# A Mamba-2 stage: diagonal products token-major in banks of their own, one state bank, gate slices inside the state chain, the prelude one unit earlier

## The chip, the cores and the metric

The kernel runs on one core of a Trainium2 chip. The metric is the device time of an execution in microseconds (us). The profile is one execution of its own, taken by the hardware profiler.

## What is computed

The reference is three blocks in a row over 512 tokens of width 1024, in float32. The first block holds a bidirectional Mamba-2 mixer (and a long convolution beside it); the change lies there. Cut to that part:

```
def ssd_scan(xs, dt, a, bm, cm, h0):          # once forward, once on flipped tokens
    cum = cumsum(dts * a, within a chunk of 128)
    decay = exp(where(lower, cum_q - cum_k, -inf))
    cb = einsum('bcqgn,bckgn->bcgqk', C, B)
    y_diag = einsum('bcgrqk,bckgrp->bcqgrp', cb * decay, xdt)        # xdt = x * dt
    states = einsum('bcqgn,bcqgr,bcqgrp->bcgrpn', B, decay_to_end, xdt)
    h_in = scan(h -> h * chunk_decay + states)     # 4 chunks, starts from the context's state
    y_off = einsum('bcqgn,bcgrpn,bcqgr->bcqgrp', C, h_in, exp(cum))
    return y_diag + y_off

y = y_f + flip(y_b) + ssm_d * xs
y = rmsnorm(y * silu(z)) @ w_ssm_out ; gates sigmoid(h @ w_gate)
```

There are 32 heads of 64 in 8 groups of 4, a state of 128, and 4 chunks of 128 tokens.

## The kernel before

The program is a row of stages that share one large SBUF buffer (`arena`) and end in a barrier: `front_blocks` (norm, modulation, input projections, both convolutions), `ssd_stage` (the recurrence), and then the later blocks, which the change doesn't touch. Activations lie transposed, features on partitions and 512 tokens along the row ("turned" means transposed by TensorE through PSUM).

**Weights.** `Flow` streams weights for projections: each job is 1024x128 weights in one of 4 ring slots (a 512 KB DMA by SyncE), and each weight is split in two: `split_high` on ScalarE (L1163) writes the rounded copy, `split_low` on VectorE (L1171) the rest. `multiply` on TensorE (L1199) then does 8 x 3 matmuls of 512 columns into a PSUM bank. Its argument `ks` restricts it to some of the 8 slices of the contraction, so a job can be interleaved with other work. A split waits for its buffer's last reader, two jobs back. The order of all of this on each engine is the order of the code; semaphores join the engines.

**`ssd_stage`.** For each group g of 4 heads (8 in all), the engines run these programs:

- TensorE: turns the group's tokens, B and context (L426), `cb` = B C (L449), z job 0, the context's state (L456), z job 1, then the three step products (L463, each 2 matmuls of 256 columns, in banks of their own), the diagonal products (L471), one slice of the gate job, the off products (L478), four slices, the y sums turned and added into the diagonal's banks (L484), three slices.
- VectorE: masks `cb` twice (L558), multiplies 8 decays with it (the "mixes", L564, between them the low split of z job 1), copies the context's state (L567, L568), and steps the state over the chunks (L574 decays it, L578 and L579 add the step product; behind step 0 the low split of the gate job). Per chunk it multiplies the off products with `exp(cum)` (L589) and sums the directions (L591). Then D x (L595), silu(z) (L600), low split of the next z job.
- ScalarE: copies the turned banks (L502), high split of z job 1, the sigmoid gate of group g-1 (L492), `first_z` (copies z 0, high split of the gate job), then the 8 segments of group g+1 (4 Relu L509 and an Exp L512 each, which wait for the row of `cum` that SyncE loads, L383), with `second_z` (copies z 1, high split of the next z job) between them, and Silu of z (L543).
- GpSimd: four long products of x with `dt` and the decays (L415, L418), two short ones for the context (L410).
- SyncE: loads row k of group g+1 once mix k of group g is done, since it goes where the mix was read from; it loads `c_g` for the next group after the off products.

```
for c in range(CH):                                   # L466, diagonal products
    for d in range(2):
        for r in range(R):
            b, half = divmod(r, 2)
            rows = slice(half * SSM_P, (half + 1) * SSM_P)
            ins = pe.matmul(turn[b][rows, c * P:(c + 1) * P], xdt[d][:, c, ...], mix[:, d * R + r, c, :], ...)
```

The second argument of a matmul is the stationary operand, the third the moving one. Float32 matmuls outside `Flow` are two records each in the profile.

**The prelude.** The sums over `dt` that the recurrence needs are made in `Front.tensor`, between the units of its projections. The last units are `dt`, then `c` 0 to 7, then weights of the modulation (`ada`). `turn_steps` (L249) stands behind `c` 1 and waits for the steps, whose last piece is L1711 on VectorE; `sum_steps` (L262 to L268) stands behind `c` 3, `sum_rows` (L282) behind `c` 6. VectorE's and ScalarE's parts (`take_steps`, `take_sums`, `decays`, `take_rows`, `store_rows`) are placed in the same units' turns.

## Time and profile before

| | |
|---|---|
| median of 3 runs | 3870.55 us (3869.74 to 3870.78) |
| profiled execution | 3869.74 us, span 3868.0 us |
| mean granted clock of TensorE | 0.984 of full speed |
| TensorE busy | 3692.1 us (95%) |
| VectorE, ScalarE, GpSimd busy | 56%, 39%, 13% |
| front stage, up to 467.5 us | TensorE busy 428.85 |
| Mamba stage, 467.5 to 764.0 us | TensorE busy 274.79, VectorE 222.32, ScalarE 211.82, GpSimd 90.13 |
| the rest, 764.0 to 3868.0 us | unchanged by the diff |

TensorE sets the pace in all stages. An engine's busy time is that of its records; TensorE's matmuls are pipelined, so each record is longer than the distance to the next, and distances of starts are what the time is made of. The idle time before a row, with its releaser, stands in brackets behind it. Times are from the span's start.

### The profile page before, as it was taken

Reading aid. Unit: us, or ns where it says so; the run is one execution under the profiler, and the core shown is the slowest. Engines: PE = TensorE matmul, PEld = TensorE weight load, DVE = VectorE, ACT = ScalarE, POOL = GpSimd, SP = SyncE. Lnnn points to the kernel's source line nnn. Section 1 sums busy time; section 2 is a strip of 40 time slices with the busy share of each in tenths; the row PEclk is TensorE's granted clock in tenths of the full one; section 3 lists DMA queues with packets and bytes.
Section 4 is the critical chain, followed back from the end, with each engine's and each line's share of the span. In section 5 each row is a group of like instructions: output and inputs, shape, how many; then the busy total and the mean of one; then the engine's idle time right before and its main releaser. Section 6 shows DMA issues by size and latency. Waiting matters only on the chain. (4 is left out here: it accounts for less than half of the span.)

```text
span 3868.0 us, 47570 instructions
## 1 busy us (share of the span) xinstructions
PE 3692.1 (95%) x19097; PEld 3052.6 (79%) x19097; DVE 2174.7 (56%) x2873; ACT 1518.5 (39%) x2395; POOL 488.8 (13%) x409
## 2 busy tenths in 40 slices
PE   8899899899999999999989989999999999998999
PEld 6788678788788888877778867888887888786887
DVE  5999478765534454445854665344435554447743
ACT  5464487543323332222622233222353332245322
POOL 3573023200000000010221200000000000044000
PEclk9999999999999999999999999999999999999999
DMA  5234544333233333333300023333332333330332
GB/s 190 80 118 133 191 141 124 95 107 95 81 96 98 95 96 95 96 97 88 106 15 0 0 89 102 96 95 95 97 88 72 98 96 95 89 114 28 98 95 85
DMA packets 597229, 364.40 MB, mean 94 GB/s; under 512 B 16775, under 2 KB 578775, under 8 KB 596519
## 3 DMA queue, kind: packets, MB, share of 16 engines
q1 hardware_dynamic: 592439, 349.91, 30.6%
q10 hardware_dynamic: 4592, 11.73, 0.8%
q8 instruction: 138, 2.26, 0.2%
q14 instruction: 60, 0.49, 0.0%
HBM read 345.70 MB, written 15.89 MB: 93 GB/s over the span
## 5 line engine op out<-in xcount | busy, mean ns | idle before, releaser
L1199 PE MATMUL later_bank<-arena 128*128 128x512 f32 (+1 forms) x6792 | 1442.0, 374 | 24.4 <-DVE arena L1171 19.9
L1199 PEld LDWEIGHTS later_bank<-arena 128*128 128x128 f32 x6792 | 1198.9, 189 | 262.9 <-DVE arena L1171 32.7
L1163 ACT ACTIVATE arena<-arena 128x1024 fp32r<-128x1024 f32 (+2 forms) x550 | 570.5, 1037 | 1614.7 <-PE later_bank L1199 777.3
L1199 PE MATMUL middle_bank<-arena 128*128 128x512 f32 x4944 | 1142.6, 392 | 22.4 <-DVE arena L1171 14.7
L1199 PEld LDWEIGHTS middle_bank<-arena 128*128 128x128 f32 x4944 | 927.9, 188 | 238.6 <-DVE arena L1171 24.3
L1171 DVE TENSOR_TENSOR arena<-arena 128x1024 fp32r<-128x1024 f32 (+2 forms) x550 | 683.0, 1242 | 585.6 <-ACT arena L1163 583.9
L1199 PE MATMUL front_bank<-arena 128*128 128x512 f32 (+3 forms) x1776 | 354.2, 360 | 19.1 <-DVE arena L1171 14.7
L1199 PEld LDWEIGHTS front_bank<-arena 128*128 128x128 f32 (+1 forms) x1776 | 295.7, 191 | 72.3 <-DVE arena L1171 16.9
L1370 POOL TENSOR_TENSOR arena<-arena 128x512 f32<-128x512 f32 x120 | 178.1, 1484 | 145.0 <-ACT arena L1615 128.3
L1199 PE MATMUL ssd_bank<-arena 128*128 128x512 f32 x576 | 147.4, 408 | 5.3 <-DVE arena L1171 5.3
L1761 DVE SCALAR_TENSOR_TENSOR arena<-arena,columns 128x512 f32<-128x512 f32 x120 | 132.5, 1159 | 4.3
L1199 PEld LDWEIGHTS ssd_bank<-arena 128*128 128x128 f32 x576 | 109.4, 193 | 29.5 <-DVE arena L1171 5.9
L1738 DVE SCALAR_TENSOR_TENSOR arena<-front_bank,columns,arena 128x510 f32<-128x510 f32 (+1 forms) x224 | 126.4, 624 | 2.7 <-ACT arena L1546 1.7
L2981 POOL MEMSET arena<- 128x512 f32 x1 | 0.5, 527 | 981.9 <-PE middle_bank L1199 981.9
L509 ACT ACTIVATE arena<-arena 128x128 f32<-128x128 f32 x256 | 81.3, 388 | 15.4 <-DMA arena<-scratch_cum 15.3
L1615 ACT ACTIVATE arena<-arena,columns 128x512 f32<-128x512 f32 x120 | 78.6, 719 | 4.3 <-POOLq L1371 3.0
L564 DVE TENSOR_TENSOR arena<-arena 128x512 f32<-128x512 f32 x64 | 75.1, 1229 | 2.2 <-ACT arena L512 2.0
L2390 POOL TENSOR_SCALAR arena<-arena,small 128x128 f32<-128x128 f32 (+3 forms) x64 | 68.6, 1086 | 48.7 <-DVE small L2563 48.7
L2379 POOL MEMSET arena<- 16x512 f32 x1 | 0.5, 514 | 566.5 <-PE later_bank L1199 566.5
L2288 DVE TENSOR_TENSOR arena<-later_bank,arena 128x512 f32<-128x512 f32 x32 | 22.1, 692 | 78.4 <-PE later_bank L1199 78.4
L1028 DVE TENSOR_TENSOR arena<-arena,branch_bank 128x512 f32<-128x512 f32 x72 | 47.8, 683 | 31.2 <-PE branch_bank L881 20.9
L2252 ACT ACTIVATE arena<-arena 128x512 f32<-128x512 f32 x32 | 20.2, 632 | 111.7 <-DVEq L2283 111.7
(469 smaller groups left out, 3481.1 us busy)
## 6 DMA issues: line engine op xcount, KB each, us to landing
arena<-in_w_in SPq DMA_DIRECT2D x114, 512.0 KB, 3.8
arena<-in_ffn_w_gate SPq DMA_DIRECT2D x76, 512.0 KB, 3.7
arena<-in_ffn_w_up SPq DMA_DIRECT2D x76, 512.0 KB, 3.7
arena<-in_w_mlp SPq DMA_DIRECT2D x64, 512.0 KB, 3.9
arena<-in_w_ada SPq DMA_DIRECT2D x48, 512.0 KB, 5.1
arena<-in_ffn_w_down SPq DMA_DIRECT2D x48, 512.0 KB, 3.8
arena<-scratch_cum SPq DMA_DIRECT2D x64, 256.0 KB, 5.5
arena<-in_gm_w_in SPq DMA_DIRECT2D x32, 512.0 KB, 3.9
```

The source lines that it names most:

```text
L509: ins = act.activation(seg[:, k, c, :], seg[:, k, c, :], ACT.Relu, scale=-1.0, bias=cum[:, c, h:h + 1])
L564: dve.tensor_tensor(mix[:, k, :, :], seg[:, k, :, :], cbm[k // R], ALU.mult).then_inc(mixes, 1)
L1028: dve.tensor_tensor(dst, dst, heads(bank[x]), ALU.add).then_inc(t_added, 1)
L1163: act.activation(self.high[q % self.AHEAD][:, 0:kb * cols], self.raw[g % RING][:, 0:kb * cols], ACT.Copy).then_inc(self.high_done, 1)
L1171: dve.tensor_tensor(self.low[g % RING][:, 0:kb * cols], self.raw[g % RING][:, 0:kb * cols], self.high[q % self.AHEAD][:, 0:kb * cols].bitc ...
L1199: ins = pe.matmul(out, still, moving, start=first and n_pass == 0, stop=last and n_pass == 2)
L1370: order.then(pool.tensor_tensor(self.u[:, b, :], self.u[:, b, :], self.prod[:, m % self.PRODUCTS, :], ALU.add))
L1615: act.activation(self.prod[:, p % self.PRODUCTS, :].rearrange("p (s t) -> p s t", s=NSEG), tap, ACT.Copy, scale=column(core, "conv_dw_w", ...
L1738: ins = dve.scalar_tensor_tensor(dst, src, w, dst, ALU.mult, ALU.add)
L1761: ins = dve.scalar_tensor_tensor(out, tap, w, out, ALU.mult, ALU.add)
L2288: dve.tensor_tensor(self.whole[:, n, :], flow.bank(up, n), self.whole[:, n, :], ALU.mult).then_inc(flow.emptied["dve"], 1)
L2390: pool.tensor_scalar(buf, buf, self.rden[:, m % NJ:m % NJ + 1], None, ALU.mult).then_inc(self.normed, 1)
```

## The change

The diagonal products swap operands: `mix` becomes stationary and `xdt` (64 columns per head) streams, so the result is token-major, in banks of its own (`diag_banks`), interleaved with the off products chunk by chunk. VectorE adds it to the y sum with one more addition per chunk, and the y sums are turned by plain transposes. The context's state and the three step products share one bank (`state_bank`), so each product waits for VectorE's addition before it; one slice of the gate job stands behind each, the fourth ahead of the last chunk's transposes, and the last four behind them. On ScalarE `first_z` moves behind segment 1 of the next group, and the first two high splits ahead of group 0's bank copies. On VectorE the low split of z job 1 moves ahead of the masks, that of the gate job ahead of the state's copies. In the front stage each step of the prelude moves one unit earlier, and `take_rows` behind that unit's short convolution.

```diff
@@ -343,8 +343,8 @@
-    turn, cb_bank, side_banks, context_bank = banks[0:2], banks[2], banks[3:5], banks[5]
-    step_banks, off_banks = (banks[6], banks[7], cb_bank), (context_bank, banks[6], banks[7], cb_bank)
+    turn, cb_bank, side_banks, state_bank, off_bank, diag_bank = banks[0:2], banks[2], banks[3:5], banks[5], banks[6], banks[7]
+    off_banks, diag_banks = (off_bank, state_bank), (diag_bank, cb_bank)
@@ -356,12 +356,10 @@
-    diag_done, off_done, ys, y_turned, y_used, z_silu, outs = (sem(n) for n in (
-        "diagonal_products", "off_products", "y_sums", "y_turned", "y_used", "z_silu", "group_out"))
+    y_done, ys, y_turned, y_used, z_silu, outs = (sem(n) for n in ("y_products", "y_sums", "y_turned", "y_used", "z_silu", "group_out"))
...
-    GATE_EARLY, GATE_LATE = 1, 5
@@ -398,7 +396,7 @@
-                sp.wait_ge(off_done, 4 * g)
+                sp.wait_ge(y_done, 8 * g)
@@ -409,8 +407,7 @@
-                    pool.wait_ge(diag_done, g)
-                    pool.wait_ge(ys, 4 * g)
+                    pool.wait_ge(y_done, 8 * g)
@@ -453,37 +450,38 @@
-                        ins = pe.matmul(context_bank[:, d * W:(d + 1) * W], bc_tm[:, c, :], xcend[d][:, c, :], start=c == 0, stop=c == CCH - 1)
+                        ins = pe.matmul(state_bank[:, d * W:(d + 1) * W], bc_tm[:, c, :], xcend[d][:, c, :], start=c == 0, stop=c == CCH - 1)
...
                 for j in range(CH - 1):
+                    pe.wait_ge(states, 4 * g + j + 1)
...
-                        ins = pe.matmul(step_banks[j][:, d * W:(d + 1) * W], b_tm[:, c, :], xend[d][:, c, :], start=True, stop=True)
+                        ins = pe.matmul(state_bank[:, d * W:(d + 1) * W], b_tm[:, c, :], xend[d][:, c, :], start=True, stop=True)
...
+                    flow.multiply(pe, gate_jobs[g], ks=[j])
+                pe.wait_ge(states, 4 * g + 4)
                 pe.wait_ge(mixes, 8 * g + 8)
                 for c in range(CH):
+                    if c >= 2:
+                        pe.wait_ge(ys, 4 * g + c - 1)
...
-                        for r in range(R):
-                            b, half = divmod(r, 2)
-                            rows = slice(half * SSM_P, (half + 1) * SSM_P)
-                            ins = pe.matmul(turn[b][rows, c * P:(c + 1) * P], xdt[d][:, c, r * SSM_P:(r + 1) * SSM_P], mix[:, d * R + r, c, :],
-                                            start=c == 0 and d == 0, stop=False)
-                ins.then_inc(diag_done, 1)
-                flow.multiply(pe, gate_jobs[g], ks=range(GATE_EARLY))
-                pe.wait_ge(states, 4 * g + 4)
+                        ins = pe.matmul(off_banks[c % 2][:, d * W:(d + 1) * W], c_g[:, c * P:(c + 1) * P], state[d][:, c, :], start=True, stop=True)
+                    ins.then_inc(y_done, 1)
+                    for r in range(R):
+                        f = slice(r * SSM_P, (r + 1) * SSM_P)
+                        for d in range(2):
+                            ins = pe.matmul(diag_banks[c % 2][:, f], mix[:, d * R + r, c, :], xdt[d][:, c, f], start=d == 0, stop=d == 1)
+                    ins.then_inc(y_done, 1)
                 for c in range(CH):
-                    for d in range(2):
-                        ins = pe.matmul(off_banks[c][:, d * W:(d + 1) * W], c_g[:, c * P:(c + 1) * P], state[d][:, c, :], start=True, stop=True)
-                    ins.then_inc(off_done, 1)
-                flow.multiply(pe, gate_jobs[g], ks=range(GATE_EARLY, GATE_LATE))
-                for c in range(CH):
+                    if c == CH - 1:
+                        flow.multiply(pe, gate_jobs[g], ks=[CH - 1])
...
-                        ins = pe.matmul(turn[b][:, c * P:(c + 1) * P], y_tm[:, c, b * P:(b + 1) * P], core.ident[:], start=False, stop=c == CH - 1)
+                        ins = pe.transpose(turn[b][:, c * P:(c + 1) * P], y_tm[:, c, b * P:(b + 1) * P], core.ident[:])
                 ins.then_inc(y_turned, 1)
-                flow.multiply(pe, gate_jobs[g], ks=range(GATE_LATE, DB))
+                flow.multiply(pe, gate_jobs[g], ks=range(CH, DB))
@@ -521,15 +519,14 @@
+            flow.split_high(act, 0)
+            flow.split_high(act, 1)
             for g in range(G):
...
                     gate(g - 1)
-                    first_z(g)
...
-                    flow.split_high(act, 0)
-                    flow.split_high(act, 1)
                     for k in range(2 * R):
@@ -537,6 +534,8 @@
+                    if g and k == 1:
+                        first_z(g)
@@ -552,20 +551,20 @@
             for g in range(G):
+                flow.split_low(dve, 3 * g + 1)
...
                 for k in range(2 * R):
-                    if k == 1:
-                        flow.split_low(dve, 3 * g + 1)
                     dve.wait_ge(exps, 8 * g + k + 1)
...
+                flow.split_low(dve, 3 * g + 2)
                 dve.wait_ge(context_weighted, 2 * g + 2)
                 dve.wait_ge(state_done, 4 * g + 1)
-                order.tick(dve.tensor_copy(state[0][:, 0, :], context_bank[:, 0:W]))
-                order.tick(dve.tensor_copy(state[1][:, CH - 1, :], context_bank[:, W:2 * W]))
+                order.tick(dve.tensor_copy(state[0][:, 0, :], state_bank[:, 0:W]))
+                order.tick(dve.tensor_copy(state[1][:, CH - 1, :], state_bank[:, W:2 * W]))
@@ -575,20 +574,21 @@
-                    order.tick(dve.tensor_tensor(state[0][:, j + 1, :], off[:, 0, :], step_banks[j][:, 0:W], ALU.add))
-                    order.tick(dve.tensor_tensor(state[1][:, CH - 2 - j, :], off[:, 1, :], step_banks[j][:, W:2 * W], ALU.add))
+                    order.tick(dve.tensor_tensor(state[0][:, j + 1, :], off[:, 0, :], state_bank[:, 0:W], ALU.add))
+                    order.tick(dve.tensor_tensor(state[1][:, CH - 2 - j, :], off[:, 1, :], state_bank[:, W:2 * W], ALU.add))
...
-                    if j == 0:
-                        flow.split_low(dve, 3 * g + 2)
                 for c in range(CH):
-                    dve.wait_ge(off_done, 4 * g + c + 1)
+                    dve.wait_ge(y_done, 8 * g + 2 * c + 1)
...
-                    order.then(dve.tensor_tensor(by_head(off), off_banks[c][:, :].rearrange("p (d r x) -> p d r x", d=2, r=R),
+                    order.then(dve.tensor_tensor(by_head(off), off_banks[c % 2][:, :].rearrange("p (d r x) -> p d r x", d=2, r=R),
...
-                    dve.tensor_tensor(y_tm[:, c, :], off[:, 0, :], off[:, 1, :], ALU.add).then_inc(ys, 1)
+                    mark = order.tick(dve.tensor_tensor(y_tm[:, c, :], off[:, 0, :], off[:, 1, :], ALU.add))
+                    dve.wait_ge(y_done, 8 * g + 2 * c + 2)
+                    order.wait(mark)
+                    dve.tensor_tensor(y_tm[:, c, :], y_tm[:, c, :], diag_banks[c % 2][:, 0:W], ALU.add).then_inc(ys, 1)
@@ -1420,12 +1420,12 @@
-            if kind == "c" and i == 1:
+            if kind == "c" and i == 0:
...
-            if kind == "c" and i == 3:
+            if kind == "c" and i == 2:
...
-            if kind == "c" and i == 6:
+            if kind == "c" and i == 5:
@@ -1553,9 +1553,9 @@
-            if kind == "c" and i == 4:
+            if kind == "c" and i == 3:
...
-            if kind == "c" and i == 7:
+            if kind == "c" and i == 6:
@@ -1699,8 +1699,6 @@
-            if kind == "c" and i == 7:
-                self.masks.take_rows(dve, self.ada_banks)
@@ -1709,10 +1707,12 @@
-            if kind == "c" and i == 2:
+            if kind == "c" and i == 1:
...
-            if kind == "c" and i == 4:
+            if kind == "c" and i == 3:
...
+            if kind == "c" and i == 6:
+                self.masks.take_rows(dve, self.ada_banks)
```

## Rows read from the trace of the kernel before

**Rows 1.** The page, part 1: busy time, share and instructions of each engine.

```profile
PE 3692.1 (95%) x19097; PEld 3052.6 (79%) x19097; DVE 2174.7 (56%) x2873; ACT 1518.5 (39%) x2395; POOL 488.8 (13%) x409
```

**Rows 2.** Timeline, TensorE, group 3: start, length, instructions, [idle before <-releaser].

```profile
597.00 5.80 PE L1199 MATMUL ssd_bank<-arena 128*128 128x512 f32 x24
602.65 2.75 PE L463 MATMUL ssd_bank<-arena 128*128 128x256 f32 x12
605.33 3.71 PE L471 MATMUL ssd_bank<-arena 128*64 128x128 f32 x64
608.97 0.96 PE L1199 MATMUL ssd_bank<-arena 128*128 128x512 f32 x3
611.47 3.72 PE L478 MATMUL ssd_bank<-arena 128*128 128x256 f32 x16 [1.54 <-DVEq L581]
614.84 3.10 PE L1199 MATMUL ssd_bank<-arena 128*128 128x512 f32 x12
...
621.63 1.03 PE L426 MATMUL ssd_bank<-ident,arena 128*128 128x128 f32 x8
```

**Rows 3.** Timelines of GpSimd, ScalarE, VectorE beside it, group 3.

```profile
591.34 4.22 POOL L415 TENSOR_TENSOR arena<-arena 128x1024 f32<-128x1024 f32 x2
595.52 5.19 POOL L418 TENSOR_TENSOR arena<-arena 128x1024 f32<-128x1024 f32 x2
...
589.58 1.05 ACT L1163 ACTIVATE arena<-arena 128x1024 fp32r<-128x1024 f32 x1
...
597.17 1.27 ACT L509 ACTIVATE arena<-arena 128x128 f32<-128x128 f32 x4
...
599.75 0.63 ACT L512 ACTIVATE arena<-arena 128x512 f32<-128x512 f32 x1
602.25 1.28 ACT L509 ACTIVATE arena<-arena 128x128 f32<-128x128 f32 x4 [1.87 <-DMA arena<-scratch_cum]
...
591.51 2.28 DVE L564 TENSOR_TENSOR arena<-arena 128x512 f32<-128x512 f32 x1
593.72 2.92 DVE L1171 TENSOR_TENSOR arena<-arena 128x1024 fp32r<-128x1024 f32 x1
596.56 7.71 DVE L564 TENSOR_TENSOR arena<-arena 128x512 f32<-128x512 f32 x7
...
604.20 0.41 DVE L567 COPY arena<-ssd_bank 128x256 f32<-128x256 f32 x1
...
606.85 1.23 DVE L1171 TENSOR_TENSOR arena<-arena 128x1024 fp32r<-128x1024 f32 x1
...
608.85 0.42 DVE L578 TENSOR_TENSOR arena<-arena,ssd_bank 128x256 f32<-128x256 f32 x1
...
609.75 0.76 DVE L574 TENSOR_TENSOR arena<-arena 128x256 f32<-128x256 f32 x2
```

**Rows 4.** Line 383, the loads of the cumulative rows, whole run.

```profile
DMA to landing us min/median/max: 3.0/5.5/7.8
```

**Rows 5.** Timeline, branch stage: matmuls of 64 and of 128 columns.

```profile
2024.26 2.00 PE L895 MATMUL branch_bank<-arena 128*128 128x64 f32 x16
...
2026.19 1.10 PE L898 MATMUL branch_bank<-arena 128*64 128x128 f32 x16
```

**Rows 6.** Timeline, TensorE: two idle times of over 2 us.

```profile
489.69 8.42 PE L1199 MATMUL ssd_bank<-arena 128*128 128x512 f32 x24 [3.42 <-DVE arena L1171]
...
2291.11 4.47 PE L1199 MATMUL later_bank<-arena 128*128 128x512 f32 x12 [2.31 <-DVE arena L1171]
```

**Rows 7.** Windows: us, busy (x) of each engine, granted clock, DMA share, GB/s.

```profile
2291.10:2293.00 1.90, 1.89 (x5) 1.50 (x6) 1.90 (x1) 0.00 (x0) 0.00 (x0) 0.50 0.02 7
```

**Rows 8.** Timeline, end of the front stage: the prelude.

```profile
405.81 0.61 DVE L1711 TENSOR_SCALAR arena<-arena,small 64x768 f32<-64x768 f32 x1
...
407.46 0.95 PE L249 MATMUL front_bank<-ident,arena 64*128 64x64 f32 x12
...
420.73 1.16 PE L262 MATMUL front_bank<-arena 128*128 128x128 f32 x8 [1.21 <-DVE arena L288]
```

## The prediction

> **What bounds the kernel now.** I read the page first: TensorE is busy for 95% of the span [rows 1], so an edit costs time where it lengthens TensorE's own work or makes it wait. The changed code is the Mamba stage (`ssd_stage`, eight groups) and the end of the front stage. I took the timeline of one steady group (g=3) on TensorE [rows 2], beside it those of VectorE, ScalarE and GpSimd [rows 3]. The reader is to see that TensorE waits in one place only between 597.00 and 621.63: 1.54 us before the off products. From the start of the step products (602.65) to the first transposes of the next group (621.63) it is 18.98 us. That stretch is what the change rewrites; I cost the new one and subtract.
>
> **Part 1, the diagonal products.** Before, `xdt` (64 columns) is stationary and `mix` streams 128 columns; heads of a pair write opposite halves of the partitions. Each matmul is two records, and 64 records take 605.33 to 608.97, 3.64 us, 57 ns each [rows 2]. After, `mix` (128x128) is stationary and 64 columns stream, all partitions written at once. That shape exists in the branch stage: 16 records take from 2024.26 to 2026.19, 121 ns each; without the tail of the last, about 116 [rows 5]. I take 118: 7.55 us a group, **+3.9**. The other bound is that 64 streamed columns cost 57 ns again, +0; the front's 64-row, 64-column transposes, 12 in 0.95 us [rows 8], stand nearest to that, but load half as many rows, so I go by the branch rows.
> The Trainium skill (TensorE: Matmul & The Clock Gate, "Back-to-back issue gap") puts an isolated matmul of up to 64 columns at about 60 cycles (25 ns); with two passes a record that is an estimate of 3.2 us a group, cheaper than now. The trace of this shape gives 121 ns and speaks against it.
>
> **Part 2, one state bank.** The three step products of a group now share one bank, so each waits until VectorE has added the one before, and the first waits until the context state is copied.
> *When is that copy made?* VectorE now does `split_low(3g+1)` ahead of the masks, and `split_low(3g+2)` between the mixes and the copy. The rows show VectorE taking turns with GpSimd: a mix submitted at 591.51 ends at 593.79, the split behind it at 596.64 after 2.92 us, and after GpSimd's last product (600.71) the mixes run at their own pace [rows 3]. New order: ScalarE's split ends at 590.63, VectorE's low split about 592.6, masks 593.9, mixes 0 to 3 take turns behind the four long GpSimd operations (ends about 595.1, 597.6, 600.1, 602.7), four more at 0.6 (the seven of 7.71 us less two turns of 2.3): 605.1, against 604.20 now [rows 3]. Then 1.2 for the split [rows 3] and 0.8 for two copies: 607.1. TensorE stands from 602.65 to 607.1: **4.45 us idle**.
> *Is ScalarE in time?* Its `split_high(3g+2)` now comes after segments 0 and 1 of group g+1, whose rows are loaded only after mixes 0 and 1 of g. Mix 1 of before ended about 598.95 and its segment began at 602.25 after waiting for the DMA [rows 3]: 3.3 us. So segment 0 runs from 598.4 with its table load (597.17 to 600.38 now) to 601.6, segment 1 (1.28 + 0.63) to 603.5, `keep_z` 0.6 like the other activations of 512 columns, split 1.05 [rows 3]: 605.1. Just in time, with no reserve.
> *The chain.* A step product is four records: 2.68/12 = 0.22 apart [rows 2], the last some 0.38 long (2.75 less eleven spacings), so VectorE adds 1.05 after their start; from its first add to its next operation 0.90 [rows 3]. 1.95 less the little that the next weight load overlaps, 1.91 a step, 5.73 for three, against 2.68 of pure products now. TensorE's own work in a step (0.9 and three gate matmuls of 0.22 each) is 1.55 and hides in it. Off products start at 607.1 + 5.7 = 612.8 (now 611.47).
>
> **Part 3, the rest of the group.** Off products 3.37 [rows 2] and diagonal products 7.55 now follow the chain: 10.9, to 623.7. A chunk takes 2.7; VectorE's work on one is three operations, each about as long as a mix (0.6 to 0.7) or less, so the 32 new adds (0.42 each, as the 256-column adds of the chain [rows 3]) and the waits on `ys` are covered and cost nothing; uncovered they would be 0.42 x 32 = 13 us. The last add lies behind twelve transposes and a gate slice. Twelve transposes 1.3 (eight take 1.03 with the tail [rows 2]), slice 0.65, four transposes 0.4, the last twelve gate matmuls 2.8: 5.15. The y sums' way through VectorE (`y_used`) is shorter than those 2.8, where now nine cover it. The load of `c_g` starts at 623.7, after the last diagonal products, and job 3g+3 behind it on SyncE's queue; `cb` of the next group needs it 8 us later, and landings take 3.0 to 7.8 us [rows 4], so nothing is late. GpSimd's wait is over long before.
> Sum: 4.45 + 5.73 + 10.9 + 5.15 = 26.2 against 18.98: **+7.2 us a group**, of which 3.9 are the diagonal products and 3.3 waiting.
> Group 0 differs: ScalarE's two weight splits (1.05 each) now precede its bank copies, but the 3.42 us wait of z job 1 [rows 6] goes away. I take +1 (0 to +3).
>
> **Part 4, the clock.** An idle of 2.31 us was followed by 12 matmuls in 4.47 us [rows 6], which the pace of 24 in 5.80 [rows 2] would do in about 3.0; the granted clock behind it was 0.50, 1.2 GHz [rows 7]. The 1.54 us of each group is followed by 16 records at full pace [rows 2]. In group 0 an idle of 3.42 was followed by 24 in 8.42, where the steady ones take 5.80 [rows 2, 6]. So the fall costs 1.5 to 2.6 us each time. The new 4.45 us idle is longer than each of these, and what follows is light, so part of the slow pace hides in the chain while it may last longer. I take 1.9 a group (bounds 0 and 3).
> The Trainium skill (TensorE: Matmul & The Clock Gate, "Why this matters for your kernels") wants no idle gaps above about 3 us; this trace already shows a fall at 2.31, and by either the new gap falls.
>
> **Part 5, the prelude.** `turn_steps` moves from behind c1 to behind c0, but needs the steps that VectorE finishes at 406.42 [rows 8]. Now it starts at 407.46 with no wait; c0 ends one job (5.5) earlier, 402.0. TensorE idles 4.5 us, and that gap lets the clock fall (1.5). In return the 1.21 us wait at the cumulative sums [rows 8] goes, because VectorE's copies come a unit earlier. The later steps have slack. **+4.8** (0 to +7): TensorE leads this stretch to its end.
>
> **Sum.** 8 x (7.2 + 1.9) + 4.8 + 1 = 78.6. The profiled execution took 3869.7 (span 3868.0 and 1.7 around it), 0.8 below the median. 3869.7 + 78.6 = 3948; with the median 3949.
>
> **Rivals.**
> *A, rows late (14%).* Landings have a median of 5.5 us against my 3.3 [rows 4]. ScalarE's path has no reserve, so up to 2.2 us come on each of seven groups: +15, 3964.
> *B, the clock holds (12%).* If the short transposes of work inside the chain and the gap's place keep the granted clock at 1, 15 and 1.5 fall away: 3932. The falls after 2.31 and 3.42 us speak against it.
> *C, cheap diagonal products (9%).* If 64 streamed columns cost 57 ns, 8 x 3.9 = 31 go: 3917. The skill's figure above would have it so; the branch rows say no.
> *D, faster (4%).* The first state copy comes before z job 1 ends, so the gate slices cover the chain. It decides if the mixes end before 601: then the 1.54 us wait goes, the chain leaves 3 x 0.36 open, the diagonal cost is as in C, and the front loses only its 1.21: 8 x (-0.5) - 1.2 = -5 to -10, 3862. GpSimd's work, which holds the mixes until 600.7, speaks against it.
> *E, no change (3%).* The same cover, but the dearer diagonal products eat part of it, or the waits of the chain move to where TensorE already waited: within 8 us of before.
>
> **How the numbers follow.** Forecast 58% (own range 3933 to 3962), A 14, B 12, C 9, D 4, E 3. 3949 is the forecast's. From 3918 to 3972 all of A, B and the forecast and some of C are held. Less than 0.2% (7.7 us) can't be told from no change. Slower 93%, within 3%, faster 4%.
>
> **What would show it.** Right: 512 diagonal records of 128x64 form at about 118 ns pace; before the step products an idle of about 4.4 us with VectorE as releaser in each group; steps 1.9 to 2.5 apart; a granted clock of 0.5 behind the gap; the start of the prelude's transposes preceded by 4 to 5 us of idle; a group's period longer by 8 to 10 us; VectorE with 32 more adds but no waits of TensorE on `ys`. Wrong: the gap shorter because the mixes end sooner, ScalarE's split named as releaser (then A), or a diagonal pace near 57 ns (C).

## The result, and the profile after

The changed kernel took 3935.5 us (median of 4 runs, 3931.4 to 3937.6) against 3870.1 us before: a ratio of 1.017, 95% interval 1.0156 to 1.0182, or +65 us. The prediction on record said 3949 (+79), range 3918 to 3972, slower with a chance of 0.93. Direction and main cause were right; the price was forecast a fifth too high, as the sum of errors of both signs.

The page of the changed kernel, part 1, and from part 5 the group of the step products (busy, mean ns, idle ahead of it, releaser):

```profile
PE 3734.2 (95%) x19033; PEld 3085.0 (78%) x19033; DVE 2190.4 (56%) x2905; ACT 1515.6 (38%) x2395; POOL 491.2 (12%) x409
...
L461 PE MATMUL ssd_bank<-arena 128*128 128x256 f32 x96 | 37.5, 530 | 30.8 <-DVEq L569 30.0
```

TensorE's busy time grew by 42.1 us [rows 1], though it has 64 records fewer. In the Mamba stage 30.0 us of idle time stand before the first step product of the eight groups, where the kernel before had 1.54 us before the off products of seven of its groups [rows 2]. Group 2 on TensorE's timeline of the changed kernel (the groups are counted from 0; [rows 2] show group 3 of the kernel before, whose groups 1 to 7 are alike):

```profile
586.04 5.80 PE L1199 MATMUL ssd_bank<-arena 128*128 128x512 f32 x24
595.52 1.77 PE L461 MATMUL ssd_bank<-arena 128*128 128x256 f32 x4 [3.68 <-DVEq L569]
596.73 1.84 PE L1199 MATMUL ssd_bank<-arena 128*128 128x512 f32 x3
598.37 1.45 PE L461 MATMUL ssd_bank<-arena 128*128 128x256 f32 x4
599.47 1.04 PE L1199 MATMUL ssd_bank<-arena 128*128 128x512 f32 x3
600.72 1.13 PE L461 MATMUL ssd_bank<-arena 128*128 128x256 f32 x4 [0.21 <-DVEq L580]
601.50 1.04 PE L1199 MATMUL ssd_bank<-arena 128*128 128x512 f32 x3
602.75 1.13 PE L470 MATMUL ssd_bank<-arena 128*128 128x256 f32 x4 [0.21 <-DVEq L580]
603.72 1.89 PE L475 MATMUL ssd_bank<-arena 128*128 128x64 f32 x16
605.45 1.08 PE L470 MATMUL ssd_bank<-arena 128*128 128x256 f32 x4
...
613.40 0.82 PE L482 MATMUL ssd_bank<-ident,arena 128*128 128x128 f32 x6
...
617.73 1.03 PE L423 MATMUL ssd_bank<-ident,arena 128*128 128x128 f32 x8
```

The reader is to see four things. There is one idle of 3.68 us, released by VectorE's copies of the context's state (L566, L567, with the queue's L569 behind them). Behind it the first gate slice (3 matmuls) takes 1.84 us where the later ones take 1.04. The three steps reach from 595.52 to 602.75, 7.23 us. And four times 16 diagonal records of the 128x64 form take 1.73 us from start to start (603.72 to 605.45), 108 ns a record.

VectorE and ScalarE ahead of that idle time, changed kernel:

```profile
593.42 1.23 DVE L1171 TENSOR_TENSOR arena<-arena 128x1024 fp32r<-128x1024 f32 x1 [0.27 <-ACT arena L1163]
594.57 0.42 DVE L566 COPY arena<-ssd_bank 128x256 f32<-128x256 f32 x1
594.90 0.41 DVE L567 COPY arena<-ssd_bank 128x256 f32<-128x256 f32 x1
...
591.87 0.58 ACT L494 ACTIVATE arena<-ssd_bank 128x512 f32<-128x512 f32 x1
592.35 1.05 ACT L1163 ACTIVATE arena<-arena 128x1024 fp32r<-128x1024 f32 x1
```

VectorE waits 0.27 us for ScalarE's split, then splits, then copies, and only then TensorE may go on. The granted clock (last but two) around it:

```profile
591.70:595.40 3.70, 0.14 (x1) 0.00 (x0) 3.35 (x6) 3.67 (x9) 0.00 (x0) 1.00 0.88 201
595.40:597.00 1.60, 1.48 (x5) 1.31 (x5) 0.76 (x2) 1.57 (x5) 0.00 (x0) 0.63 1.09 397
597.00:598.40 1.40, 1.40 (x5) 0.88 (x4) 0.92 (x3) 1.15 (x5) 0.00 (x0) 0.50 1.06 368
598.40:600.00 1.60, 1.60 (x7) 1.33 (x7) 0.73 (x3) 1.57 (x4) 0.00 (x0) 0.75 0.94 288
600.00:603.00 3.00, 2.58 (x11) 1.57 (x10) 2.12 (x6) 2.97 (x9) 0.00 (x0) 1.00 0.04 11
```

The granted clock falls behind the idle time to 0.50, the level of 1.2 GHz, and is back at 2.4 GHz before the chain ends. It falls to 0.50 in all eight groups of this execution, in group 5 only one step into the chain. The end of the front stage, to be laid beside [rows 8]:

```profile
407.05 1.51 PE L249 MATMUL front_bank<-ident,arena 64*128 64x64 f32 x12 [4.48 <-DVE arena L1709]
408.50 12.56 PE L1199 MATMUL front_bank<-arena 128*128 128x512 f32 x48
422.27 1.16 PE L262 MATMUL front_bank<-arena 128*128 128x128 f32 x8 [1.21 <-DVE arena L288]
```

The 4.48 us wait is there, the slow pace behind it too (48 matmuls in 12.56 us, 11.17 in the kernel before), and the 1.21 us wait at the sums, which I had let go, has stayed.

**The whole difference by places** (spans of the profiled executions, 3868.0 and 3937.6: +69.6). The Mamba stage starts at 474.80 against 467.52: +7.3. The off products of groups 0 and 7 start at 516.83 and 816.73 against 505.07 and 753.47, so a group takes 42.84 against 35.49: +7.36, seven times, 51.5. Ahead of the first of these and behind the last another 4.5 and 5.0 are added, that is an eighth group and 2.2 more for group 0. What comes after the stage: +1.3.

### The profile page after: what moved, and what is told of

It reads as the page before. It is cut to its first block and busy times, and to the rows that moved or that the text cites. A ratio compares the mean times of both kernels' runs of the same rounds, so it can differ in the third digit from the quotient of the medians.

```text
span 3937.6 us, 47531 instructions
## 1 busy us (share of the span) xinstructions
PE 3734.2 (95%) x19033; PEld 3085.0 (78%) x19033; DVE 2190.4 (56%) x2905; ACT 1515.6 (38%) x2395; POOL 491.2 (12%) x409
## 5 line engine op out<-in xcount | busy, mean ns | idle before, releaser
L1199 PE MATMUL ssd_bank<-arena 128*128 128x512 f32 x576 | 157.2, 421 | 1.7 <-DVE arena L1171 1.7
L461 PE MATMUL ssd_bank<-arena 128*128 128x256 f32 x96 | 37.5, 530 | 30.8 <-DVEq L569 30.0
```

The lines of the kernel that those rows point to most:

```text
L1199: ins = pe.matmul(out, still, moving, start=first and n_pass == 0, stop=last and n_pass == 2)
```

## The experiments

### The prelude alone

The kernel before, with each piece of the prelude one unit earlier on all engines, and nothing else.

```diff
-            if kind == "c" and i == 1:          # turn_steps
+            if kind == "c" and i == 0:
...
-            if kind == "c" and i == 3:          # sum_steps
+            if kind == "c" and i == 2:
```

> The kernel before with the prelude's moves alone (each step one unit earlier, the whole front stage as in the changed kernel). The trace of the changed kernel starts the Mamba stage 7.3 us later, so theory T (TensorE waits 4.5 us for the steps, the clock falls behind it, and the 1.2 us wait at the sums stays) expects +7.3 us (+5 to +9). My forecast had +4.8, since it let the 1.2 us wait go. Rival (hidden: the end of the stage is set by the stores of the long convolution): within 2 us.

Measured: 3878.66 us, ratio 1.0022 (1.0013 to 1.0032), +8.9 us. The price is real, and nearer to the trace's 7.3 than to my 4.8.

### The changed kernel without the prelude's moves

The same edit, taken back in the changed kernel.

```diff
-            if kind == "c" and i == 0:          # turn_steps
+            if kind == "c" and i == 1:
```

> The changed kernel with the two orders of the prelude put back as the kernel before has them. Theory (the prelude's cost is a thing by itself, and the kernel before with it alone was 8.9 us longer): 7 to 10 us less than the changed kernel, so +55 to +58 on the kernel before, with the Mamba stage beginning at 467 to 468 us. Rival (the lead of the first stage is partly slack in the changed kernel, which waits longer in group 0): under 4 us less.

Measured: 3930.1 us, ratio 1.0147 (1.0131 to 1.0162) against 1.017. By the medians it is +58 on the kernel before where the changed kernel is +65, so 7 us less; the ratios make it 9, and so do the spans of the profiled executions (3928.5 against 3937.6). The Mamba stage starts at 465.38, 9.4 earlier than in the changed kernel and 2.1 earlier than in the kernel before, whose wait at the stage's start is longer (6.21 us against 3.98). Added to one kernel or taken from the other, the moves are worth 7 to 9 us, so they are a term of their own.

In the last group of this run the idle time before the chain was 3.31 us, and the clock did not fall:

```profile
800.01 1.10 PE L461 MATMUL ssd_bank<-arena 128*128 128x256 f32 x4 [3.31 <-DVEq L569]
...
800.00:802.00 2.00, 1.79 (x7) 1.23 (x7) 1.47 (x4) 1.00 (x1) 0.00 (x0) 1.00 0.00 0
```

Its chain took 6.07 us, where those of the groups before it took 7.01 to 8.03.

### The new shape alone

The kernel before, with the diagonal products in their new shape into the turning banks. It leaves the diagonal products out of y.

```diff
-                            ins = pe.matmul(turn[b][rows, ...], xdt[d][:, c, ...], mix[:, d * R + r, c, :], ...)
+                            ins = pe.matmul(out, mix[:, d * R + r, c, :], xdt[d][:, c, f], start=d == 0, stop=d == 1)
```

> The kernel before with the diagonal products in the new shape alone: mix stationary, 64 columns stream, 64 records a group as before, written token-major into the two turn banks. The diagonal products are left out of y, since VectorE's addition is left out, and the y sums are turned by the same two-record matmuls. Theory T: the changed trace has 16 records in 1.73 us, 108 ns, so 6.9 us against 3.64 a group, +26 us in all (+24 to +29). Rival C (64 streamed columns cost half): 0.

Measured: 3884.01 us, ratio 1.0035 (1.0021 to 1.0049), +14, where I expected +24 to +29. Its timeline:

```profile
607.32 7.25 PE L471 MATMUL ssd_bank<-arena 128*128 128x64 f32 x64
614.38 0.95 PE L1198 MATMUL ssd_bank<-arena 128*128 128x512 f32 x3
615.17 3.62 PE L477 MATMUL ssd_bank<-arena 128*128 128x256 f32 x16
```

The block takes 7.06 us from start to start, 110 ns a record, against 57 in [rows 2]. So the new form is dearer than the old one, and rival C is out. The number of streamed columns does not explain it: the transposes' records (L426 in [rows 2]), with the same 128x128 stationary operand and 128 streamed columns, are 109 ns apart as well (eight in 1.03 us, each 0.27 long), and those of `cb` (L449) 112. What these slow forms share is a stationary operand of 128 columns, where the old form had 64; no run varies that alone. But the bracket before the off products is gone: placed where TensorE had to wait for VectorE anyway, 1.54 of the 3.4 us are free. In the changed kernel the block stands behind the wait and pays in full.

### The order of the splits alone

The kernel before, with the moved splits and `first_z`. TensorE also gets a wait for the first mix ahead of the step products; nowhere does it stand idle there for 0.4 us or more.

```diff
+                pe.wait_ge(mixes, 8 * g + 1)
...
+                    if g and k == 1:
+                        first_z(g)
...
+                flow.split_low(dve, 3 * g + 1)
...
+                flow.split_low(dve, 3 * g + 2)
                 dve.wait_ge(context_weighted, 2 * g + 2)
...
-                    if j == 0:
-                        flow.split_low(dve, 3 * g + 2)
```

> The kernel before with the moved splits alone: on VectorE the low split of z job 1 ahead of the masks and that of the gate job ahead of the state copies, on ScalarE first_z behind segment 1 and the two first splits ahead of the copies; banks, shapes and TensorE's order as before. Theory T: the state copies come 2.2 us later, the chain behind them loses the split it held (1.1), so the off products start 1.1 to 1.5 us later and the idle time before them grows from 1.5 to about 2.9 us, over the 2.3 at which the clock was seen to fall: +1.2 and up to +1.5 a group, +10 to +22 us. Rival (the order alone makes the wait before the chain, with the shared bank innocent): +25 to +30. Rival (order innocent): below 3.

Measured: 3884.92 us, ratio 1.0039 (1.0024 to 1.0053), +15. Timeline and granted clock:

```profile
620.39 5.41 PE L479 MATMUL ssd_bank<-arena 128*128 128x256 f32 x16 [2.20 <-DVEq L583]
...
622.00:624.00 2.00, 2.00 (x6) 1.55 (x6) 1.12 (x2) 1.97 (x7) 0.00 (x0) 0.50 0.00 0
```

The wait before the off products grew from 1.54 to 2.20 us in this group (1.68 to 2.91 in the first seven), and behind each of these the clock falls: the 16 records take 5.41 us where they took 3.72 [rows 2]. In the last group the wait is 1.39 and they take 3.72. The split ahead of the copies delays the whole chain on VectorE.

### The changed kernel with step banks of its own

```diff
+                pe.wait_ge(mixes, 8 * g + 1)
                 for j in range(CH - 1):
-                    pe.wait_ge(states, 4 * g + j + 1)
...
-                        ins = pe.matmul(state_bank[:, d * W:(d + 1) * W], b_tm[:, c, :], xend[d][:, c, :], ...)
+                        ins = pe.matmul(step_banks[j][:, d * W:(d + 1) * W], b_tm[:, c, :], xend[d][:, c, :], ...)
```

> The changed kernel with a bank of its own for each of the three step products (the off, diagonal and cb banks, free at that time), so that TensorE no longer waits for VectorE before each. Theory T: VectorE's chain of copies and adds (1.76 us a step) still sets the start of the off products, which comes 1.5 to 2.2 us sooner than with the shared bank: -12 to -18 us against the changed kernel, so +47 to +53 against before. Rival (the shared bank makes all the waiting): -26 us against the changed kernel, +39 against before. Rival (the bank costs nothing): +65.

Measured: 3926.06 us, ratio 1.0142 (1.0125 to 1.0159), +56, 9 less than the changed kernel; less than expected. TensorE no longer waits for the copies, but comes to the off products early. Timeline:

```profile
594.84 1.13 PE L471 MATMUL ssd_bank<-arena 128*128 128x256 f32 x4 [1.99 <-DVEq L581]
...
675.90 1.72 PE L471 MATMUL ssd_bank<-arena 128*128 128x256 f32 x4 [1.92 <-DVEq L581]
```

A second wait, 1.94 us in group 2, stands in front of the first of these at the first gate slice, for VectorE's split (L1172). The single bank thus costs little by itself; VectorE's chain is late with either, and the wait only changes its place and splits in two. In groups 1 to 3 the clock falls behind neither wait (1.00 in the windows of the chain). In group 4 it falls to 0.50 behind the 1.92 us shown above, in groups 0, 5 and 6 behind the first wait (2.88, 2.07 and 2.24 us), and in group 7 among the diagonal products behind 1.93 us. So a part of what the banks could have given went to the clock.

### The changed kernel with VectorE's splits put back

```diff
-                flow.split_low(dve, 3 * g + 2)
                 dve.wait_ge(context_weighted, 2 * g + 2)
...
+                    if j == 0:
+                        flow.split_low(dve, 3 * g + 2)
```

The low split of z job 1 goes back between the mixes in the same way.

> The changed kernel with VectorE's two low splits back where they were (z job 1 behind the first mix, the gate job's behind step 0); ScalarE's order, banks and shapes as changed. Theory T: the state copies come 1.5 to 2.4 us sooner, so the idle time before the step products shrinks from 3.8 to about 1.5 to 2.3 us and the clock may hold (1.3 a group); against that the split now lies inside the chain, and the second step product is queued behind the gate slice that waits for it (+1.9 a group). Net -8 to -16 us against the changed kernel, +49 to +57 against before. Rival (the split's place is what costs): -25 or more.

Measured: 3950.62 us, ratio 1.0204 (1.0188 to 1.0221), +79: 14 more than the changed kernel, where I expected 8 to 16 less. Timeline:

```profile
596.40 1.10 PE L461 MATMUL ssd_bank<-arena 128*128 128x256 f32 x4 [2.33 <-DVEq L569]
599.72 1.65 PE L1201 MATMUL ssd_bank<-arena 128*128 128x512 f32 x3 [2.22 <-DVE arena L1173]
601.16 1.91 PE L461 MATMUL ssd_bank<-arena 128*128 128x256 f32 x4
...
606.78 1.13 PE L470 MATMUL ssd_bank<-arena 128*128 128x256 f32 x4 [0.20 <-DVEq L580]
```

The first wait shrank as I said. But the first gate slice stands right behind step 0 on TensorE and needs the split that now follows step 0 on VectorE: 2.22 us inside the chain, with step 1 queued behind. The clock falls there too (0.50 from 600 us on), in all eight groups, and the chain takes 10.4 us against 7.55 in the mean. I had not asked who is queued behind the moved operation's reader. Given the slices' place, the early split was the better order.

### The clock: the idle time filled

The changed kernel, with 14 matmuls of 128 columns ahead of the first state wait whose result nothing reads.

```diff
+                for n in range(14):
+                    pe.matmul(diag_bank[:, n % 4 * P:(n % 4 + 1) * P], core.ident[:], core.resid[:, n % DB, 0:P], ...)
```

> The changed kernel with 14 extra 128-column matmuls (identity by a residual tile, result unused) on TensorE ahead of the wait for the first state, 3.0 us of work in an idle time of 3.8. Theory T: the granted clock holds, the chain with its gate slices takes 5.9 us where it took 7.2: -8 to -12 us against the changed kernel, +53 to +57 against before. Rival (the chain is bound by VectorE's adds and the clock costs nothing): the same as the changed kernel, +65. If the work overshoots the gap: up to +3.

Measured: 3926.77 us, ratio 1.014 (1.0124 to 1.0157), +55: 10 less than the changed kernel, with more work. Timeline:

```profile
588.16 3.29 PE L458 MATMUL ssd_bank<-resid,ident 128*128 128x128 f32 x28
591.83 1.13 PE L463 MATMUL ssd_bank<-arena 128*128 128x256 f32 x4 [0.38 <-DVEq L571]
...
597.93 1.13 PE L472 MATMUL ssd_bank<-arena 128*128 128x256 f32 x4 [0.21 <-DVEq L582]
```

The clock is 1.00 and the chain takes 6.10 us, 2.03 a step, in each of the eight groups. In the changed kernel the eight chains take 7.02 to 8.05, 7.55 in the mean. So the fall costs 1.45 us a group. The group whose clock held by itself in the run without the prelude's moves says the same (6.07).

### All diagonal products ahead of the state chain

The changed kernel, with the 64 diagonal products as cover for VectorE's split and copies.

```diff
+                pe.wait_ge(mixes, 8 * g + 8)
+                for c in range(CH):
+                    for r in range(R):
+                        for d in range(2):
+                            ins = pe.matmul(diag_banks[c // 2][...], mix[:, d * R + r, c, :], xdt[d][:, c, f], ...)
```

> The changed kernel with all diagonal products of a group, in the new shape and in the same two banks, issued ahead of the wait for the first state instead of between the off products. Theory T (their place costs as much as their shape, since ahead of the wait they cover it): TensorE waits 1.4 us for the last mix, works 7.0 us through VectorE's split and copies, and the chain of 5.9 follows at full clock: the group is 3.5 to 4 us shorter, -28 to -32 us against the changed kernel, +33 to +37 against before. Rival (only the shape counts): within 10 us of the changed kernel.

Measured: 3976.97 us, ratio 1.0274 (1.0258 to 1.029), +106: 40 more than the changed kernel where I expected about 30 less. Timeline and windows:

```profile
549.92 7.33 PE L462 MATMUL ssd_bank<-arena 128*128 128x64 f32 x64 [1.46 <-DVE arena L562]
...
592.57 11.78 PE L462 MATMUL ssd_bank<-arena 128*128 128x64 f32 x64 [1.46 <-DVE arena L562]
604.14 2.02 PE L467 MATMUL ssd_bank<-arena 128*128 128x256 f32 x4
...
614.74 1.13 PE L475 MATMUL ssd_bank<-arena 128*128 128x256 f32 x4 [0.90 <-DVE arena L591]
...
592.00:594.00 2.00, 1.44 (x13) 1.47 (x14) 1.80 (x3) 1.97 (x6) 0.00 (x0) 1.00 0.75 211
594.00:596.00 2.00, 2.00 (x15) 2.00 (x15) 1.27 (x4) 1.97 (x6) 0.00 (x0) 0.72 1.10 389
596.00:600.00 4.00, 4.00 (x21) 4.00 (x21) 0.00 (x0) 3.66 (x9) 0.00 (x0) 0.50 0.81 256
```

In group 2 the block took 11.8 us: behind a wait of only 1.46 us the clock fell to 0.50 and stayed there for some 13 us (0.50 in the windows from 596 to 608), though TensorE was fully busy in them. In group 1 the same block behind the same wait took 7.33. Seven groups of this execution have the wait of 1.46 us; in four of them the block is slow (11.8 to 12.6), in three it is not. In group 0 the wait is 0.52, and the clock held. The profiled execution took 3962.4 us, 15 below the median, at a mean clock of 0.977; the three others had 0.971 to 0.973, so they probably had more slow groups, though no trace of them is kept. Besides, off products without diagonal products between them now wait for VectorE's three operations a chunk (the 0.90 us).

### The same, with the wait ahead of it filled

```diff
+                for n in range(7):
+                    pe.matmul(off_bank[:, n % 4 * P:(n % 4 + 1) * P], core.ident[:], core.resid[:, n % DB, 0:P], ...)
```

> The kernel with all diagonal products ahead of the first state wait took 3977 us (+105 on the kernel before), and in it the diagonal block took 11.78 us for 64 records, at a granted clock of 0.50, behind a wait of 1.46 us. This kernel is the same with 7 matmuls of 128 columns, whose result nothing reads, ahead of that wait. Theory (the wait ahead lowers the clock, and the block, once low, doesn't raise it): with the wait filled the clock holds, the block takes 7.1 to 7.3 us, and with nine groups at 4.5 us less each the kernel lands about 40 us lower, at +60 to +68 us on the kernel before. Rival (the block of 64-column products lowers the clock by itself): the block stays near 11.8 us and the kernel at about +105 us. What stays in either case: VectorE's three operations a chunk, which the products with the state wait for, 1.78 us a chunk.

Measured: 3936.67 us, ratio 1.0172 (1.0156 to 1.0187), +66: 40 less than without the seven matmuls. Timeline and a window:

```profile
590.55 1.73 PE L458 MATMUL ssd_bank<-resid,ident 128*128 128x128 f32 x14
592.11 7.32 PE L464 MATMUL ssd_bank<-arena 128*128 128x64 f32 x64
...
596.00:600.00 4.00, 4.00 (x36) 3.92 (x35) 0.00 (x0) 3.63 (x9) 0.00 (x0) 1.00 0.73 230
```

The block is the same, the clock is 1.00 all through, and it takes 7.15 us from start to start; its row says 7.32 to 7.36 in all eight groups. So the block alone does not lower the clock; it takes the wait ahead of it. The total shows why cover alone brings nothing: the kernel is back at the changed kernel's time. In group 2 TensorE stands idle for 2.4 us at the off products and the turning, and the filling itself takes 1.6.

### Turning with matmuls against the identity

```diff
-                        ins = pe.transpose(turn[b][:, c * P:(c + 1) * P], y_tm[...], core.ident[:])
+                        ins = pe.matmul(turn[b][:, c * P:(c + 1) * P], y_tm[...], core.ident[:], start=True, stop=True)
```

> The changed kernel with its 64 turning instructions a group written as matmuls against the identity again, as the kernel before has them. Theory (a transpose leaves one record in the trace where a matmul against the identity leaves two, and the forecast's term for this step had two): 64 more records a group, the part behind the diagonal takes about 5.15 us instead of 4.33 us, and nine groups give +6 to +7 us on the changed kernel, so about +72 on the kernel before. Rival (VectorE's sums and the copies set the pace there, so the records lie beside them): no difference to the changed kernel, +65.

Measured: 3948.12 us, ratio 1.0195 (1.0181 to 1.0209), +76, about 11 more than the changed kernel, above the +6 to +7 expected. The expectation miscounted: there are 8 turning instructions a group and 64 in the kernel, in eight groups, so the edit adds 8 records a group. From the first turning instruction to the next group it takes 5.29 us in each group, against 4.35: +0.94, eight times 7.5. Of the rest 2.2 us lie in the chains (7.82 us in the mean against 7.55), where the low clock lasted longer in most groups; what is left over I have not separated. The plain transpose is one record and is a real gain of the change, one that the forecast did not count.

### Relief for VectorE in the kernel before

Since VectorE's way from the last mix to the last state sets the wait, ScalarE takes the copies of the context's state, behind its segment 0.

```diff
+            def keep_context(g):
+                act.wait_ge(state_done, 4 * g + 1)
+                if g:
+                    act.wait_ge(off_done, 4 * g)
+                act.activation(state[0][:, 0, :], context_bank[:, 0:W], ACT.Copy).then_inc(context_copied, 1)
+                act.activation(state[1][:, CH - 1, :], context_bank[:, W:2 * W], ACT.Copy).then_inc(context_copied, 1)
...
-                order.tick(dve.tensor_copy(state[0][:, 0, :], context_bank[:, 0:W]))
-                order.tick(dve.tensor_copy(state[1][:, CH - 1, :], context_bank[:, W:2 * W]))
-                order.wait(order.n)
+                dve.wait_ge(context_copied, 2 * g + 2)
```

> The kernel before with the two copies of the context's state on ScalarE (behind segment 0 of the next group), not on VectorE. Theory T: VectorE's chain sets the start of the off products in the kernel before too, so it starts 0.8 us sooner and the 1.5 us wait shrinks by that: -6 us (-4 to -7), the clock unchanged. Rival (ScalarE comes late with the copies, its segments wait for the rows): +0 to +10.

Measured: 3863.8 us, ratio 0.998 (0.9971 to 0.9989), -7.7, a little more than the -4 to -7 expected. The wait before the off products is 0.64 us where it was 1.54. Then the gate's low split was moved behind the chain's last step as well (and the gate slice ahead of the off products behind them):

```diff
-    GATE_EARLY, GATE_LATE = 1, 5
+    GATE_EARLY, GATE_LATE = 0, 4
...
-                    if j == 0:
+                    if j == CH - 2:
```

> The kernel before with ScalarE taking the eight copies of the context state behind segment 0 (that alone gave -7.7 us, and left 0.64 us of wait ahead of the off-diagonal products) and the low part of the gate's split moved on VectorE behind the chain's splits. Theory (what VectorE does between the chain's last product and its last split is what TensorE waits for): the remaining 0.64 us goes as well, nine groups, and the kernel is 8 to 12 us under the kernel before. Rival (the gate's projection wants its low part at once, so the wait only moves): no better than the -7.7 us, or back towards 0.

Measured: 3860.75 us, ratio 0.9973 (0.9963 to 0.9983), -10.1, in the range given, though the wait did not vanish. What is left, from the chain of waits of this kernel (in all, times, longest):

```profile
PE ssd_bank L477 <- DVEq L588: 2.7, 7, 0.4
```

Before, this was 1.54 in each of seven groups. This version is faster than both kernels. That the second edit adds anything to the first is not shown by the times, as the two intervals overlap; the shorter wait is what speaks for it.

## Why the prediction was right, and where it was off

The mechanism of a group held: TensorE leads, it now waits for VectorE's split and copies, then walks a chain that has one bank. Three terms beside it did not: the records of the turning, the wait at the sums, and what group 0 waits for. The number alone would not decide it, as rival B's 3932 lies nearer to the measured 3935.5 than the forecast's 3949; the granted clock of 0.50 does. That the total came within 14 us owes something to errors that cancel. By the prediction's own terms, in us a group:

| step | forecast | measured |
|---|---|---|
| Part 2: idle before step 0 | 4.45 | 3.75 (30.0 / 8) |
| Part 2: three steps at full clock | 5.73 | 6.10 |
| Part 3, with Part 1: off and diagonal products | 10.9 | 10.65 |
| Part 3: turning and last slices | 5.15 | 4.35 |
| Part 4: clock | 1.9 | 1.45 |
| less the stretch before [rows 2] | 18.98 | 18.98 |
| sum | +9.1 | +7.3 |
| Part 3: group 0 beside it | +1 | +2.2 |
| Part 5: prelude | +4.8 | +7.3 |

- **Part 1** held in kind and was a little too dear. The branch stage's rows were the right neighbours: 108 ns a record in the changed kernel, 110 in the kernel with the shape alone, forecast 118, against 57 for the old shape. The Trainium skill (TensorE: Matmul & The Clock Gate, "Back-to-back issue gap") gives about 60 cycles for an isolated matmul of up to 64 columns, and says in the same place that in a stream of weight loads and matmuls both set the spacing. Here each matmul has a stationary operand of its own, so the prediction's estimate of 3.2 us a group from the isolated figure did not fit the case: the block took 7.06 us in the kernel with the shape alone.
- **Part 2** held in kind, with the idle 0.7 too long: mixes and copies were through sooner than my count of turns with GpSimd gave. "ScalarE just in time, with no reserve" is the 0.27 us that VectorE waits for it; rival A (+15) didn't come. A step is 2.03, not 1.91.
- **Part 3** failed in the turning and in group 0. I counted two records for each of the 8 transposes of a group, as the kernel before has them; they are one each, and the run with the identity shows the difference, 0.94 a group. Group 0 came out at 2.2, inside its 0 to 3, but not as forecast. I had priced ScalarE's two splits ahead of its bank copies at 1.05 each. They also wait for their weights, and the copies, and behind them TensorE, wait with them:

```profile
482.37 1.06 ACT L1163 ACTIVATE arena<-arena 128x1024 fp32r<-128x1024 f32 x1 [11.70 <-DMA arena<-in_w_in]
...
485.55 2.46 PE L423 MATMUL ssd_bank<-ident,arena 128*128 128x128 f32 x10 [8.82 <-ACT arena L500]
```

 The waits that go in return (1.92 and 3.42 us before the z jobs, of which 1.72 stays) and the slow clock behind them (24 matmuls in 7.38 and 8.42 us, now in 6.02 and 5.75) make up for most of it, so the small sum is in part luck. The waits on `ys` were none, as said, but only because the diagonal products stand between the off products: ahead of the chain, the wait appears.
- **Part 4** held in kind, with 1.9 for what measured 1.45. The clock falls in each group of the changed kernel (rival B is out); the price is shown by the run that fills the idle time.
- **Part 5** failed at the sums. The wait of 1.21 us at the sums didn't go. VectorE's copies (L288) were moved a unit earlier, but on VectorE they still stand behind that unit's split and short convolution, and both come with TensorE's own, later pace:

```profile
416.81 1.23 DVE L1171 TENSOR_TENSOR arena<-arena 128x1024 fp32r<-128x1024 f32 x1 [5.75 <-ACT arena L1163]
417.95 3.10 DVE L1738 SCALAR_TENSOR_TENSOR arena<-front_bank,columns,arena 128x510 f32<-128x510 f32 x4
421.19 1.02 DVE L288 COPY arena<-front_bank 128x384 f32<-128x384 f32 x2
```

 Both reader and writer moved by one unit, so their distance stayed. With 4.48 of idle, 1.39 at the slow clock in the next 48 matmuls (12.56 against 11.17) and 0.56 in the transposes themselves, the rest of 7.3 is there but for 0.9.

The errors: 8 x (7.3 - 9.1) = -14, +1.2, +2.5 and +1.3 behind the stage give -9 on 78.6, the 69.6 of the spans. The medians differ by 65, so 4 us more of the miss lie between one profiled execution and the median.

What stays open: what decides whether a wait of 1.5 to 3.3 us lowers the clock (last section), whether it is the stationary operand's width that makes the new form dear, and the rest of the identity run beyond its records and its chains.

## What to carry to other kernels

When several engines hand a chain round, an operation moved on one of them must be asked about twice: what it delays on its own engine, and who stands queued behind its reader. The splits put back looked like a repair and made the kernel slower for want of the second question. The diagonal products as cover made it slower through the clock, and with the clock held they brought nothing, since TensorE then waited further on. A dear block costs least ahead of a wait that exists anyway (1.54 of 3.4 us free here), and a wait on a busy engine is best shortened at its source: two small copies given to ScalarE brought 7.7 us where a rearrangement of a stage cost 65.

## What was not expected of the hardware

- Whether a short idle time lowers the clock is not a matter of its length alone. Behind 1.46 us, ahead of 64-column products, it fell in four groups of seven, to 0.50 for some 13 us, and held in the other three. With step banks of their own it held behind waits of up to 2.27 us in groups 1 to 3 and fell behind 1.92 us in group 4. It held behind 1.54 us in seven groups of the kernel before, and behind 3.31 us in the last group of the run without the prelude's moves; it fell behind 1.68 to 2.91 us in the kernel with the moved splits. The Trainium skill (TensorE: Matmul & The Clock Gate, "Why this matters for your kernels") wants no idle gaps above about 3 us; here gaps of half that were at times enough, and one of 3.31 us was not.
- Adding work can save time: 14 matmuls a group for nobody gave 10 us back in the changed kernel, seven a group gave 40 in the order with the diagonal products first.
- Streaming 64 columns with a 128-column stationary operand costs 108 to 110 ns a record, as streaming 128 does (109 to 112), where streaming 128 with a 64-column stationary operand costs 57.
